# The residual sum of a hybrid decoder layer, moved from GpSimd to VectorE behind the rotation products

### What is the reference?

```python
# x (16, 2048, 1024) f32; per core 2 sequences = 32 chunks of 128 positions
shift, scale, gate = split(silu(c) @ w_ada + b_ada)
h    = rmsnorm(x, g_pre) * (1 + scale) + shift
gu, gv, gg, rq, rk, rv, rg = split(h @ w_in)            # 7 x 512 columns
y_gmlp = gu * (tril(ws) @ group_layernorm(gv) + b) * silu(gg)      # within a chunk
q, k = rotary(rq), rotary(rk)
o    = decay_mask * (q k^T) @ rv + q @ state            # state runs from chunk to chunk
y_ret  = group_layernorm(o) * silu(rg)
z    = rmsnorm(concat(y_gmlp, y_ret) @ w_out, g_post)
out  = x + gate * z                                     # the residual sum
```

### What was edited?

The residual sums of chunks 0 to 27 leave GpSimd; VectorE does them, in each step behind `rot_cos` and `rot_sin`. The sums of chunks 28 to 31 were VectorE's already and keep their place. The store and the next write of `tmpz` wait on VectorE's counter.

```diff
 # sync engine, store of chunk c
-                    if c < G - LO:
-                        e.wait_ge(s_["pool_res"], c + 1)
-                    else:
-                        e.wait_ge(s_["dve_res"], c - (G - LO) + 1)
+                    e.wait_ge(s_["dve_res"], c + 1)
 # gpsimd, step s
                 if s < G:
                     lnr_(s)
-                if 0 <= c - 1 < G - LO:
-                    res(c - 1)
                 if s < G:
                     ln(s)
 # vector
             def zt(c):
                 e.wait_ge(s_["pool_zr"], c + 1)
-                if 1 <= c <= G - LO:
-                    e.wait_ge(s_["pool_res"], c)
-                elif c > G - LO:
-                    e.wait_ge(s_["dve_res"], c - (G - LO))
+                if c >= 1:
+                    e.wait_ge(s_["dve_res"], c)
...
+            def res(c):
+                e.wait_ge(s_["dve_zt"], c + 1)
+                e.wait_ge(d_[f"xb{c % 3}"], 16 * (c // 3 + 1))
+                e.tensor_tensor(out=xb[c % 3][:], in0=xb[c % 3][:], in1=tmpz[:], op=ALU.add).then_inc(s_["dve_res"], 1)
 # vector, step s
                 if c >= 1:
                     zt(c - 1)
                 if c - 1 >= G - LO:
...
+                    res(c - 1)
...
                 if s < G:
                     rot_cos(s)
                     rot_sin(s)
+                if 0 <= c - 1 < G - LO:
+                    res(c - 1)
                 if s == G:
                     ug_yg(G - 1)
```

More of the change, by code:

```diff
@@ L36 @@
     "dve_ug dve_yg dve_rot dve_vp dve_msk dve_T dve_zr dve_zt dve_res "
-    "pool_r0 pool_rs pool_gr pool_yr pool_lv pool_lr pool_lb pool_gv pool_gb pool_ln pool_rot pool_res pool_zr"
+    "pool_r0 pool_rs pool_gr pool_yr pool_lv pool_lr pool_lb pool_gv pool_gb pool_ln pool_rot pool_zr"
 ).split()
@@ L337, in zr_ @@
                 e.tensor_tensor(out=zr[c % 2][:], in0=zra[c % 2][:], in1=neghalf[:, 0:1], op=ALU.pow).then_inc(s_["pool_zr"], 1)
[L339 to L342, removed]
             for c in range(N0):
@@ L1075, in _ @@
                 if c - 1 >= G - LO:
-                    e.wait_ge(s_["dve_zt"], c)
-                    e.wait_ge(d_[f"xb{(c - 1) % 3}"], 16 * ((c - 1) // 3 + 1))
-                    e.tensor_tensor(out=xb[(c - 1) % 3][:], in0=xb[(c - 1) % 3][:], in1=tmpz[:], op=ALU.add).then_inc(s_["dve_res"], 1)
+                    res(c - 1)
                 if s < G:
```

### What did one profiled run look like?

How to read it: one execution, slowest core, us unless ns; L and a number is a source line. 1 busy time by engine, 2 the same in 40 slices (tenths; PEclk the granted TensorE clock), 3 DMA queues, 4 the chain that set the end, 5 groups by cost and what they waited for, 6 DMA issues and landing times.

```text
span 662.9 us, 12671 instructions; the slowest of 8 cores (659.4 to 662.9 us)
## 1 busy us (share of the span) xinstructions
PE 579.2 (87%) x3266; PEld 276.0 (42%) x3266; DVE 372.9 (56%) x1134; ACT 355.2 (54%) x830; POOL 372.8 (56%) x502
## 2 busy tenths in 40 slices
PE   0169877999999999999999999999989999999965
PEld 0123433544444444444444444444444444444432
DVE  1036633866766555655565667655565556566635
ACT  2234146663546666666656565656666665655342
POOL 2136163555656666766666565656666666666640
PEclk9999898999999999999999999999999999999998
DMA  8999999535545555554445545455554443443334
GB/s 136 194 314 209 197 187 193 141 96 115 126 112 144 142 145 143 105 145 133 133 127 142 134 127 137 120 136 144 144 134 123 126 134 91 110 112 84 85 104 158
DMA packets 112013, 92.53 MB, mean 140 GB/s; under 512 B 89800, under 2 KB 95304, under 8 KB 111944
## 3 DMA queue, kind: packets, MB, share of 16 engines
q1 hardware_dynamic: 103928, 79.15, 43.9%
q0 software_dynamic: 8016, 12.58, 12.8%
HBM read 65.76 MB, written 16.78 MB: 125 GB/s over the span
## 4 chain that ended last, share of the span: by engine, by line
POOL 37%; DMA 17%; PE 16%; DVE 13%; issue 12%; ACT 2%; POOLq 1%; DVEq 1%; SPq 0%; ACTq 0%
DMA qkT<-qk 12%; POOL xb L342 7%; POOL qk L317 5%; DVE tmpz L980 5%; POOL qk L316 5%; POOL vln L308 5%; DMA stage<-w_ada 5%; POOL lnr L300 4%; POOL gnr L324 4%; DVE lnst L885 3%; PE pr L413 3%; PE pq L481 2%; PE p L413 2%; POOL rstd L292 2%; PE pq L413 2%
## 5 line engine op out<-in xcount | busy, mean ns | idle before, releaser
L413 PE MATMUL pr<-w_in_sb,hT 128*128 128x512 bf16 x760 | 174.9, 380 | 0.0
L725 ACT ACTIVATE vh<-pr,lnb,lnr 128x128 f32<-128x128 f32 x120 | 45.2, 458 | 186.7 <-POOL lnb L302 186.7
L413 PE MATMUL p<-w_in_sb,hT 128*128 128x512 bf16 x520 | 123.5, 381 | 0.2 <-ACT vh L725 0.2
L413 PE MATMUL pq<-w_in_sb,hT 128*128 128x512 bf16 x512 | 117.6, 382 | 1.9 <-DVE tmpz L980 1.8
L413 PEld LDWEIGHTS pr<-w_in_sb,hT 128*128 128x128 bf16 x760 | 73.8, 98 | 90.1 <-issue 4.6
L474 PE MATMUL pq<-w_out_sb,yT 128*128 128x512 bf16 x480 | 108.5, 379 | 0.0
L297 POOL TENSOR_TENSOR lnr<-lnmv,eps 128x4 f32<-128x4 f32 x32 | 6.4, 199 | 177.3 <-DVE lnmv L889 177.3
L971 DVE TENSOR_SCALAR zra<-zss 128x1 f32<-128x1 f32 x32 | 6.8, 213 | 165.3 <-ACT junk L759 165.3
L704 ACT ACTIVATE hT<-hT,shT,gsT 128x128 bf16<-128x128 bf16 x200 | 79.6, 493 | 0.0
L413 PEld LDWEIGHTS pq<-w_in_sb,hT 128*128 128x128 bf16 x512 | 48.5, 98 | 57.6 <-issue 4.5
L474 PEld LDWEIGHTS pq<-w_out_sb,yT 128*128 128x128 bf16 x480 | 47.0, 98 | 56.6
(11 more groups left out here) (136 smaller groups left out, 798.2 us busy)
## 6 DMA issues: line engine op xcount, KB each, us to landing
xf<-x SPq DMA_DIRECT2D x32, 512.0 KB, 4.0
xb<-x SPq DMA_DIRECT2D x32, 512.0 KB, 3.3
out<-xb SPq DMA_DIRECT2D x32, 512.0 KB, 2.7
w_in_sb<-w_in POOLq DMA_DIRECT2D x10, 512.0 KB, 28.3
stage<-w_ada POOLq DMA_DIRECT2D x8, 512.0 KB, 13.4
stage<-w_ada POOLq DMA_DIRECT2D x2, 1024.0 KB, 52.0
xb<-w_in SPq DMA_DIRECT2D x3, 512.0 KB, 11.8
gp<-w_in SPq DMA_DIRECT2D x2, 512.0 KB, 15.1
```

What stands on the lines that cost most here:

```text
L413: ins = e.matmul(ps, lhsT=hT[c % 3][:, k, :], rhs=w_in[:, k, col0:col0 + 512], start=(k == 0), stop=(k == 7))
L725: ins = e.activation(out=vh[:, qs], in_=b_gv(c)[:, qs], func=AF.Identity, scale=lnr[c % 2][:, q:q + 1], bias=lnb[c % 2][:, q:q + 1])
```

### How fast was the old version?

| what | value |
|---|---|
| time, median of 3 runs | 667.33 us (664.33 to 736.08) |
| the profiled execution | 664.64 us, span of its slowest core 662.9 us |
| busy share PE / DVE / ACT / POOL | 87% / 56% / 54% / 56% |
| residual sum on GpSimd (L342) | 28 times 2358 ns, 66.0 us busy |
| chain that ended last | POOL 37%, DMA 17%, PE 16%, DVE 13%, issue 12% |
| VectorE idle before `zra` (L971) | 165.3 us over 32 |
| out<-xb / xb<-x, median time to landing | 2.7 / 3.3 us |

### Did it help?

Run time went up by 3.6%.

The changed kernel took 689.29 us (688.51 to 692.23) against 667.33 us: 1.0361 times as long, 95% interval 1.0338 to 1.0385. The 736.08 us among the runs of before was disturbed and is not in that ratio. The profiled execution took 692.23 us.

The account below looks back on a forecast made before the run. The prediction took a loop through the engines, closed by TensorE every 17.5 us, as the bound. Gains of 13.5 us (loop) and about 1 us (tail), less a third to a half for overlapping transfers, led to 657 us, range 647 to 674.

Parts of the forecast that it names:

- GpSimd's queue sets the last part of the loop: In each chunk's loop: layer-norm factors, residual sum (2.36 us), then vln precede the scores; TensorE waits 0.87 us per chunk.
- vln can start 0.5 us earlier: On GpSimd, vln near 393.0 instead of 393.50, after vh: 0.5 us per chunk, 13.5 us over 27 chunks.
- The sum runs in idle time of VectorE: After the sine product: VectorE's sum, 1.22 us a time, fits over five idle microseconds and costs VectorE nothing.
- the overlap gives back a third to a half of the gain: In the transpose's queue: later sum and store bring the xb load close ahead of qkT, returning that share of the gain.
- the gain that was forecast: In each chunk of the loop: 0.5 us saved by the earlier vln, under the 0.87 us TensorE has to give.
- the 0.8 us that the forecast's rows give: Load's lead over the qkT transpose: load near 398.4, "barely ahead", where it used to lead by over 3 us.
- The forecast's own sum: Whole kernel: 13.5 us over the loop and about 1 us in the tail, less a third to a half for overlap.
- The strongest way to the other side: At the qkT transpose: served after the 512 KB load, 1.3 us later or more; about 687 us; slower by over 2%: 0.17.

Follow-up runs that it names:

- run 24: Not a label: "that run" is the changed kernel with PSUM operand and xb load behind the transposes, 658.98 us; 24 counts the sums with PSUM operand.

### Why was the prediction wrong?

The forecast was 657 us, a gain; the kernel took 689.29 us. The cause is that moving the sum lengthened two paths that end at TensorE's scores, each by enough to set the loop of a chunk, which went from 17.63 to 18.56 us. First, VectorE's sum reads two SBUF tiles, and GpSimd's next instruction stands still until it is over: `rstd`, a factor of one number per partition, took 1.56 us in place of 0.55. Second, the later sum made the store and the next load of xb late, so that this 512 KB load led the qkT transpose in the same queue by a median of 1.70 us in place of 3.35. The number that shows it: with the sum's second operand taken from PSUM the kernel took 690.25 us, with the load issued behind the transposes 681.9 us, and with both 658.98 us, against 666.77 us for the kernel before, measured together with them. On the slowest core TensorE's clock adds to this: in the changed kernel it fell to 1.2 GHz 13 times in the loops of the eight cores (170 to 600 us), never before the change, and the core with five falls took 690.5 us, the one with none 679.4. Cores that kept 0.992 or more of the clock show the two causes without it: 659.4 to 663.4 us before, 676.6 to 681.1 with the change, 671.4 to 674.5 with the PSUM operand, 672.4 to 675.6 with the load last, 650.1 to 655.3 with both.

- "TensorE waits for qkT at the scores, and GpSimd's queue sets the last part of the loop": right. TensorE waits for qkT at the scores in every kernel here, 12.3 us in total between 150 and 610 us with both edits, 20.0 before and 39.0 after the change.
- "vln can start 0.5 us earlier, which is 13.5 us over the loop": the first half was right; `vln` ended 0.41 us earlier (9.27 to 8.86 us into the chunk). The step that failed is the one behind it, that the rest of GpSimd's queue would follow unchanged; the sum of the forecast has no term for a hold. From there to the last group-norm factor it took 3.34 us in place of 2.34, and the 0.41 us won became 0.6 us lost.
- "The sum runs in idle time of VectorE, so it costs VectorE nothing": true of VectorE and of no use. It was only asked what VectorE waits for, not what else stops while it adds. One such sum added to the kernel before, into a tile that nobody reads, cost 20.6 us (687.4 against 666.77) while every transfer kept its place.
- "The store ends later, the load closes up to the transpose, and the overlap gives back a third to a half of the gain": the right mechanism at too small a size. With GpSimd freed of the hold, the load ahead of the transpose costs the loop 1.0 us (18.32 against 17.33 us with the load behind it), twice the gain that was forecast, not half of it. In the changed kernel itself the load led by 1.70 us and not by the 0.8 us that the forecast's rows give (the transpose at 399.70 us before the change, 0.5 earlier, and the load near 398.4), since the hold made the transpose late as well. The forecast's own sum, 14.5 us won and a third to a half of it given back, gives 657.7 to 660.1 us, a little over its 657.
- "The strongest way to the other side: the load is served first, the transpose lands 1.3 us later, the loop is 0.8 us longer and the kernel takes 687 us", at a chance of 0.17 for slower: this named one of the two causes and nearly the time, but the time by luck. No row gave the 1.3 us; in the changed kernel the transpose took 0.28 us longer to land (3.52 against 3.24), and qk was ready 0.6 us later (14.66 against 14.06 us into the chunk) by the hold, which was not among the ways that were looked at. With the hold removed the load alone gave 690.25 us, with a landing 0.9 us later (4.14 against 3.24).

The Trainium skill, in "SBUF — State Buffer", section "Who interferes with whom", says that a VectorE instruction with two SBUF inputs contends with a GpSimd instruction that reads SBUF, and that the engine that comes later is blocked. The traces agree: `rstd` ended 0.41 us after the sum's end (median where the two met), and ran in 0.56 us when the sum had one SBUF input.

In numbers per chunk: the hold alone keeps the loop at 18.35 us (load behind the transposes), the load alone at 18.32 us (PSUM operand), both at 18.56 us, neither at 17.33 us. What the move can win is seen in the last one: 0.3 us per chunk, 1.25% of the time, less than the 0.5 us per chunk that was forecast, since TensorE then waits only 0.26 us at the scores. In that run 24 of the 28 moved sums had the PSUM operand, and their results were not the scaled product plus x, so it measures the cost and is no replacement.

### What carries over to other kernels?

Before work goes from GpSimd to VectorE, look at what GpSimd does in the time in which VectorE would do it: here a sum of two SBUF tiles stopped GpSimd for its length, though VectorE was idle there. Follow also what the moved result starts: here a store and a load that ended up in front of the one transpose on the path. When two paths end at the same wait, undoing one may show nothing; undo both before either is called harmless. And compare the cores that kept their clock as well as the slowest ones: the PSUM operand brought those from 676.6 to 681.1 us down to 671.4 to 674.5, and the slowest core nothing.

### What did the hardware show that was not expected?

- The hold goes both ways. VectorE's extra sum took 1.60 us where it began while GpSimd's `vln` still ran (422.51, with `vln` until 423.03); the changed kernel's sum took 1.22 us. The rotation product, the same instruction with one operand from PSUM, took 1.22 us beside the same `vln`, which kept its 1.28 us; so it is the operand, and not the multiply-add form of the PSUM experiment, that spares GpSimd.
- The hold needs no large GpSimd instruction: `rstd` works on one number per partition and lost 1.0 us.
- A fall of the clock cost nothing where the load was out of the way: with the extra sum in the kernel before it fell 28 times between 170 and 600 us, and chunks with a fall in their first 10 us took 18.43 us (median), the others 18.62.
- A transpose behind a 512 KB load on the same queue lands later the closer it follows: in the changed kernel, a mean of 4.41 us with a lead under 0.5 us (11 chunks), 3.65 us with 1.2 to 1.6 us (60 chunks) and 3.45 us with 2.0 to 2.5 us (67 chunks); its mean before was 3.32 us, with a median lead of 3.35 us. The Trainium skill, in "DMA: Bandwidth & Descriptors", section "Queues, rings and completion order", says that each DMA engine takes the descriptors of one queue in their order, which fits these numbers.
